# Splitting the router's low-half subtractions into four parts and building the dense tables block by block

## The diff under test

The subtraction for each block of 128 tokens is cut into two, over the slices 0 to 3 and 4 to 7. One of the four parts stays ahead of the wait for the ranks; the other three stand behind the tables, the last of them behind the copy of the expert starts (`btab`). The table of a block is finished (comparison, then the second comparison with its addition) before that of the next block is begun. TensorE waits for the parts that its group of four slices needs.

```diff
--- before.py
+++ after.py
@@ -1268,13 +1268,14 @@
                 step(v.tensor_tensor(r16[1], r16[3], r16[5], ALU.add), member_ready)
                 step(v.tensor_tensor(r1[7], r1[6], r1[4], ALU.subtract), rexp_in)
 
-                def low_tokens(b_):
-
+                def low_tokens(b_, half):
+
+                    k_ = slice(half * KD // 2, (half + 1) * KD // 2)
                     dve.wait_ge(hi_split, TB * L + b_ + 1)
-                    own.inc(v.tensor_tensor(xlo[b_][:, :, :], xs[:, b_, :].rearrange("p (r k) -> p k r", k=KD),
-                                            xhi[:, :, b_, :].bitcast(F32), ALU.subtract), lo_split)
-
-                low_tokens(0)
+                    own.inc(v.tensor_tensor(xlo[b_][:, k_, :], xs[:, b_, :].rearrange("p (r k) -> p k r", k=KD)[:, k_, :],
+                                            xhi[:, k_, b_, :].bitcast(F32), ALU.subtract), lo_split)
+
+                low_tokens(0, 0)
                 dve.wait_ge(rank_done, L + 1)
                 rk, cnt = rank[:, :, 0:NE], bank(5)[:, 2 * NE:3 * NE]
                 own.inc(v.scalar_tensor_tensor(out=rk, in0=bank(5)[:, 0:TB * NE].rearrange("p (b e) -> p b e", b=TB),
@@ -1286,16 +1287,15 @@
                 own.inc(v.tensor_reduce(pos[0], r16[1], AX.X, ALU.add), dve_step)
                 step(v.tensor_reduce(pos[1], r16[2], AX.X, ALU.add))
                 for b_ in range(TB):
-                    own.inc(v.tensor_scalar(pdense[:, b_, :], iota, pos[0][:, b_, :], None, ALU.is_equal), dve_step)
-                for b_ in range(TB):
-                    if b_ == 0:
-                        own.wait()
+                    step(v.tensor_scalar(pdense[:, b_, :], iota, pos[0][:, b_, :], None, ALU.is_equal))
                     own.inc(v.scalar_tensor_tensor(out=pdense[:, b_, :], in0=iota, scalar=pos[1][:, b_, :],
                                                    in1=pdense[:, b_, :].bitcast(F32), op0=ALU.is_equal, op1=ALU.add),
                             dense_ready)
-                dve.wait_ge(lo_split, TB * L + 1)
-                low_tokens(1)
+                low_tokens(0, 1)
+                own.wait()
+                low_tokens(1, 0)
                 own.inc(v.tensor_copy(btab[:, :], base), base_ready)
+                low_tokens(1, 1)
 
                 step(v.tensor_scalar(nx, cnt, float(CAP), None, ALU.is_gt))
                 for i in range(2, S // CAP):
@@ -1749,8 +1749,8 @@
                             t.matmul(bank(BANKS[k]), xhi[:, k, b, :], pdense[:, b, :], start=(b == 0), stop=False)
                     for k in range(k0, k0 + 4):
                         for b in range(TB):
-                            if k == 0:
-                                pe.wait_ge(lo_split, TB * L + b + 1)
+                            if k == k0:
+                                pe.wait_ge(lo_split, 4 * L + (4 if k0 else 1 + 2 * b))
                             ins = t.matmul(bank(BANKS[k]), xlo[b][:, k, :], pdense[:, b, :], start=False,
                                            stop=(b == TB - 1))
                         ins.then_inc(gathered, 1)
```

## The computation

```python
def hierarchical_moe(h, w_grp, b_grp, w_exp, b_exp, w1, w3, w2):
    """Top-1 expert group, then top-2 SwiGLU experts inside it."""
    grp_logits = (t @ w_grp).astype(f32) + b_grp.astype(f32)
    grp_prob = jax.nn.softmax(grp_logits, axis=-1)
    g_sel = jnp.argmax(grp_logits, axis=-1)
    ...
    in_grp = jnp.take_along_axis(exp_logits, g_sel[:, None, None], axis=1)[:, 0]
    top_v, top_i = lax.top_k(in_grp, TOP_K)
    top_w = jax.nn.softmax(top_v, axis=-1) * g_w
    expert_id = g_sel[:, None] * EXPERTS_PER_GROUP + top_i
    ...
    for e in range(N_EXPERTS):
        hid = jax.nn.silu(t @ w1[e]) * (t @ w3[e])
        out = out + gate[:, e:e + 1] * (hid @ w2[e])
    return out.reshape(B, S, D)
```

## Where the time went without the edit

| | us |
| --- | --- |
| median of 3 runs | 1044.42 (1041.46 to 1045.41) |
| the profiled execution | 1045.56 |
| its span in the profile | 1043.7 |
| TensorE busy in the span | 976.3 (94%) |
| VectorE busy | 352.0 (34%) |
| ScalarE busy | 341.8 (33%) |
| GpSimd busy | 306.9 (29%) |
| low-half subtractions (line 1274), 4 in all | 2.02 each |
| dense tables (lines 1289 and 1293), 8 operations in all | 0.44 and 0.70 each |

### Profiler output for the unedited kernel

The page is one execution under the profiler, slowest core; times in us unless marked ns, Lnnn a source line. Parts: engine busy times, 40 slices in busy tenths (PEclk is TensorE's granted clock), DMA queues, the critical chain, the costliest instruction groups (busy, mean ns, idle before and its releaser), DMA issues.

```text
span 1043.7 us, 16114 instructions
## 1 busy us (share of the span) xinstructions
PE 976.3 (94%) x6408; PEld 709.9 (68%) x6420; DVE 352.0 (34%) x725; ACT 341.8 (33%) x598; POOL 306.9 (29%) x293
## 2 busy tenths in 40 slices
PE   5999998999989999988889999999998999999995
PEld 4987897898765555545479878789875555455452
DVE  3251454213272333322330035421327233233234
ACT  5654323445521111101164534444552111111112
POOL 3874752752500000000058800175240000000000
PEclk9999999999979999999999999999998999999999
DMA  9994442232457999999996734233255899999951
GB/s 347 394 289 159 165 161 81 100 143 81 185 218 323 426 423 424 425 426 424 409 378 217 263 111 153 81 118 125 81 205 219 365 427 425 424 422 427 419 241 41
DMA packets 54678, 280.47 MB, mean 269 GB/s; under 512 B 2472, under 2 KB 3504, under 8 KB 38064
## 3 DMA queue, kind: packets, MB, share of 16 engines
q1 hardware_dynamic: 53088, 276.55, 67.2%
q10 hardware_dynamic: 1488, 2.48, 0.7%
HBM read 275.62 MB, written 1.06 MB: 265 GB/s over the span
## 4 chain that ended last, share of the span: by engine, by line
PE 78%; DMA 8%; DVE 6%; ACT 4%; issue 2%; SPq 1%; POOL 1%; DVEq 0%; ACTq 0%; POOLq 0%
PE ps L1481 23%; PE ps L1765 21%; PE ps L1794 10%; DMA ring<-in_moe_w 6%; PE ps L1497 5%; PE ps L1499 3%; PE ps L1803 2%; PE ps L1710 1%; PE ps L1551 1%; PE ps L1695 1%; PE ps L1453 1%; PE ps L1749 1%; PE ps L1533 1%; PE ps L1776 1%; SPq L524 1%
## 5 line engine op out<-in xcount | busy, mean ns | idle before, releaser
L658 POOL TENSOR_TENSOR arena_r<-ring,arena_r 128x512 fp32r<-128x512 f32 x112 | 145.4, 1307 | 182.9 <-ACT arena_r L708 176.7
L1765 PE MATMUL ps<-ring,arena 128*64 128x256 f32 x1536 | 176.4, 384 | 5.3 <-DMA ring<-in_moe_w 5.3
L1765 PEld LDWEIGHTS ps<-ring,arena 128*64 128x64 f32 x1536 | 109.9, 138 | 71.6 <-issue 21.3
L621 POOL COPY arena<-arena 128x256 f32 x64 | 23.9, 400 | 408.3 <-PE ps L1765 303.0
L658 POOL TENSOR_TENSOR vmem_r<-ring,kmem_r 128x512 fp32r<-128x512 f32 x80 | 106.4, 1344 | 77.2 <-ACT kmem_r L708 72.9
L1794 PE MATMUL ps<-ring,xs 128*64 128x512 f32 x384 | 87.7, 598 | 4.8 <-DMA ring<-in_moe_w 3.1
L708 ACT ACTIVATE arena_r<-ring 128x512 fp32r<-128x512 f32 x112 | 68.8, 633 | 65.8 <-PE ps L1481 65.8
L1349 DVE SCALAR_TENSOR_TENSOR hT_r<-ps,st,hT_r 64x512 fp32r<-64x512 f32 x64 | 48.0, 750 | 124.8 <-ACT hT_r L927 123.7
L934 ACT ACTIVATE xs<-ps 128x256 f32<-128x256 f32 x32 | 12.3, 383 | 222.4 <-PE ps L1765 222.3
L1481 PE MATMUL ps<-arena_r,hT_r 128*128 128x512 f32 x256 | 70.7, 396 | 2.2 <-issue 2.2
L708 ACT ACTIVATE kmem_r<-ring 128x512 fp32r<-128x512 f32 x80 | 49.3, 629 | 57.2 <-PE ps L1481 56.9
(11 more groups left out here) (304 smaller groups left out, 1536.1 us busy)
## 6 DMA issues: line engine op xcount, KB each, us to landing
ring<-in_moe_w SPq DMA_DIRECT2D x66, 2048.0 KB, 19.4
spare<-in_moe_w SPq DMA_DIRECT2D x10, 2048.0 KB, 17.5
arena<-in_moe_w SPq DMA_DIRECT2D x10, 2048.0 KB, 22.5
extra<-in_moe_w SPq DMA_DIRECT2D x10, 2048.0 KB, 22.3
ring<-in_even_w_in SPq DMA_DIRECT2D x6, 2048.0 KB, 20.9
ring<-in_xa_wkv SPq DMA_DIRECT2D x6, 2048.0 KB, 11.5
ring<-in_odd_w_qkv SPq DMA_DIRECT2D x6, 2048.0 KB, 23.6
ring<-in_xa_wq SPq DMA_DIRECT2D x4, 2048.0 KB, 8.9
```

The costliest lines, as they stand in the source:

```text
L621: g_.tensor_copy(hsel[:, k, (e % 2) * CAP:(e % 2 + 1) * CAP], hd[:, k, bass.ds(at, CAP)]).then_inc(hsel_ready, 1)
L658: g_.tensor_tensor(lo, ring[:, slot(L, u), k * 512:(k + 1) * 512], hi.bitcast(F32), ALU.subtract).then_inc(piece_lo, 1)
L1765: ins = t.matmul(bank(to)[64 * c:64 * c + 64, r * S:(r + 1) * S], tokens[:, k, :], w[:, k, c, :], start=(k == 0), stop=(k == KD - 1))
```

## Forecast, written ahead of the run

VectorE was taken to set the pace ahead of the gather, TensorE to bound the gather itself. Gains of 0.8 us and 0.7 us in the two layers, 1.5 of 1044.4 us, gave 1042.9 us, between 1040.8 and 1045.0.

## Measured

New time over old: 0.9967, so close to no change.

| | before | after |
| --- | --- | --- |
| median | 1044.05 us (19 executions, 1040.91 to 1048.38) | 1040.06 us (19 executions, 1036.42 to 1046.51) |
| the profiled execution | 1045.56 us, span 1043.7 | 1041.86 us, span 1040.0 |
| TensorE busy | 976.3 us | 973.8 us |
| VectorE busy | 352.0 us | 352.8 us |
| mean granted clock, as a share of the full one | 0.9810 (26 executions) and 0.9825 (23) | 0.9861 (19) |

The ratio of the times is 0.9967, with a 95% interval of 0.9956 to 0.9979: the change takes off 3.4 us (2.2 to 4.6). The means of the times, 1043.82 and 1040.42 us, stand in that ratio; the medians lie 4.0 us apart. The mean clocks of the kernel before come from the two later sessions in which it ran beside the experiments.

What follows compares the result with a forecast made beforehand.

Steps and rivals of the forecast that it cites:

- That TensorE waits for VectorE ahead of the gather, and that the change shortens this wait: First layer: TensorE waits 2.98 us for the first dense table; with the change it starts about 1.0 us earlier.
- An earlier start of 1.0 us, 0.6 from the half subtraction and 0.4 from the tables: Gather's start: half subtraction ends before the ranks, position arithmetic 0.6 us earlier; first table needs fewer operations, 0.4 us.
- 0.8 us of it passed on in the first layer and 0.7 us in the second: Gain counted per layer, 0.8 and 0.7 us; half the first layer's gather runs near the lower clock.
- The expert table: Second layer: ready 0.6 us later, near 798.7, while its matmul would stand near 798.6; may give back part of the gain.
- The weight stream: Stands still from 303 to 310 us until experts free buffers, so an earlier gather starts it earlier too.
- the sum of 1.5 us: Whole kernel: 0.8 us in the first layer and 0.7 us in the second, off 1044.4 us.
- The way to a slower kernel: Second layer's gather: new waits keep TensorE's last 24 matmuls at the lower clock, 4.8 us; time about 1047.7 us.

## Afterwards

### Why the prediction was partly wrong

The prediction was 1042.9 us, between 1040.8 and 1045.0; the kernel took 1040.06 us. The direction and the place were right, the size (1.5 us) was less than half of the 3.4 us that came. A further 0.4 us of the distance is the kernel before itself: the forecast started from the median of three executions, 1044.42 us, and over 19 executions it was 1044.05 us.

**The main cause.** In the pair of traces TensorE starts the gather of the router 1.33 us earlier in each layer, of which 1.22 and 0.83 us reached the first expert: 2.05 us of the measured 3.4 us. The rest goes with the clock. Over its executions the changed kernel was granted a mean clock of 0.9861 of the full one, the kernel before 0.9810 and 0.9825 in two sessions; at the two levels 1.2 and 2.4 GHz that is about 29 us of an execution at the lower one instead of 36 to 40 us (twice the missing share, times the span). Filling the wait ahead of the gather can move this clock: the kernel before with more idle matmuls in that wait (matmuls whose product nobody uses), and with the gather starting when it did, took 2.5 us less with four more of them and 4.5 us less with eight more, at mean clocks of 0.9869 and 0.9893. That the change raised the clock in the same way, by its shorter wait, isn't shown.

**That TensorE waits for VectorE ahead of the gather, and that the change shortens this wait: right.** The wait fell from 2.98 to 2.05 us in the first layer and from 2.80 to 2.06 us in the second.

**An earlier start of 1.0 us, 0.6 from the half subtraction and 0.4 from the tables: too small in the first term.** The tables gave 0.40 us. The half subtraction gave 0.93 us. The 0.6 us were read from the end of the rank matmuls, on the premise that the half subtraction ends before them. In the trace before, they came late: from 291 to 295 us the granted clock was 0.52, idle matmuls were still running when the ranks could have begun, and they ended 1.49 us after the start of the last small step ahead of the subtraction. In the changed kernel's trace they ended 1.09 us after it, and the half subtraction, not the ranks, ended last, after 1.28 us. Where the ranks are late the forecast holds: in two gathers with the changed VectorE work, one without idle matmuls behind the ranks and one with eight, the ranks ended 1.46 and 1.44 us after that step, VectorE waited 0.2 us for them, and the gather started 4.10 and 4.08 us after it, about 1.0 us less than the 5.12 and 5.13 us before.

**0.8 us of it passed on in the first layer and 0.7 us in the second: the way was right, the sizes were 1.22 and 0.83 us.** The expert table did come too late in the second layer, as the prediction said it might: 0.48 us later, where 0.6 were expected, and it held TensorE for 0.52 us. The weight stream was no obstacle in the first layer: the queues' share was 0.00 from 303 to 310 us before and from 304 to 309 us after. In the second layer it still ran as the gather began and had all but stopped ahead of the first expert (0.00 from 797 to 803 us before, 0.02 from 793 to 799 us after).

**The step that failed: the sum of 1.5 us held only the earlier start and took TensorE's clock as given.** A change of the clock stood in it at nothing, and the runs show a higher mean clock, 0.9861 against 0.9810 and 0.9825. What the executions show is a kernel whose time goes with its clock: over the 19 of the changed kernel the granted clock ranged from 0.980 to 0.991, and the two ends are the slowest and the fastest of them, 1046.51 and 1036.42 us. Within the executions of each kernel, 131 in all, one microsecond more at the lower clock went with 0.23 us more time (a line fitted to each kernel's own executions, with one common slope; fitted to one kernel alone, 0.16 to 0.34). By that, the 7 to 11 us fewer at the lower clock are worth an estimated 1.7 to 2.5 us, which with the 2.05 us of earlier start makes 3.8 to 4.6 us where 3.4 (2.2 to 4.6) were measured.

The same line tells what is left when the clock is taken out. At equal clock the changed kernel's executions lie 1.7 and 1.9 us (each with 0.6 either way) under those of the kernel before in its two sessions, near the 2.05 us of the earlier start. The two kernels that only got more idle matmuls lie within 0.3 us of the kernel before (0.7 and 1.0 either way): as far as this tells, all of their gain goes with the clock.

On the clock, the Trainium skill, "TensorE: Matmul & The Clock Gate", section "Terms", puts the penalty at about the throttled time times the share of pulses left out, which at half rate is half of it. These executions show 0.23 and not 0.5, and the measurement decides.

**The way to a slower kernel, the second layer's gather kept at the lower clock by new waits, did not come.** The new wait of 0.52 us came, but the second layer's gather after it was granted the full clock.

**What stays open.** Why the changed kernel's mean clock is higher isn't known. In its one trace both gathers still began at the lower clock (eight high matmuls in 3.75 and 3.54 us), as in the kernel before. From the last small step ahead of the subtraction to the first expert, TensorE spent an estimated 12 us at the lower clock before and 10 us after, both layers together (from the clocks of the windows); most of what the pair differs by lies elsewhere, from 660 to 670 us (0.83 before, 1.00 after) and in the 10 us ahead of that step in the second layer (0.72 and 1.00). Nor does the gather decide an execution: the traced one with the subtraction split and the tables as before had about 14 us at the lower clock in that stretch and was the fastest of its twelve, 1038.54 us; the traced one of the changed kernel with eight idle matmuls had about 1 us there and was the slowest of its nine, 1043.56 us. So where in an average execution the changed kernel saves its low-clock time isn't shown. The share of the clock rests on a line through executions that differ by chance, not on a run that holds the clock still: taking the idle matmuls out of the changed kernel left 2.2 us of the gain (0.8 to 3.7), which overlaps with the whole.

### What to carry to other kernels

A wait of the matrix engine can have two prices: its length, and what it does to the clock of the work around it; look at both when costing a change that shortens such a wait, and try idle matmuls in the wait first, which here gave as much (1040.20 us) as reordering VectorE's work did (1040.06 us). The two don't add where the faster gather then runs into the work that was pushed back: with both, the kernel took 1040.16 us. When reading a trace, note the granted clock ahead of each duration that enters a sum, and compare several executions by time and mean clock before an unexplained microsecond is given to the change.

### What the runs showed of the hardware

The granted clock differs from one execution to the next of the same kernel: over 49 executions of the kernel before, its mean lay between 0.977 and 0.988 and the times between 1041.61 and 1048.84 us. In the traces of the eight kernels, one execution each, the gather ran at the lower clock, from its first matmul or within its first eight, after every idle time of 1.76 us and more, ten in all, and at the full clock after 0.98, 0.91, 0.99 and 1.65 us and after none; but it ran at the lower one after 1.44 us as well. The length of that wait alone therefore doesn't decide a single case. In some of these traces TensorE had also waited 1.8 us for VectorE just ahead of the rank matmuls: so it was ahead of the gather after 1.44 us, but also ahead of the one after 0.99 us, which ran at the full clock.
